# Root tables set by hand, gv normalisation in two steps, and a new order of products, banks and transposes in a decoder trunk on 8 cores

### What is the reference?

```python
DEPTH, D_MODEL, WINDOW, CHUNK, D_FF = 2, 1024, 128, 128, 2816      # 16 prompts of 2048, 128 samples of 8

def layer_norm(x, g, b):
    xf = x.astype(jnp.float32)
    mu = xf.mean(-1, keepdims=True)
    var = jnp.square(xf - mu).mean(-1, keepdims=True)
    return ((xf - mu) * lax.rsqrt(var + LN_EPS) * g + b).astype(x.dtype)

def token_mixer(x, ...):
    h = x @ w_in
    q, k, v, gu, gv, sb, sc, sh = jnp.split(h, offs, axis=-1)
    attn = swa_attend(...)           # exp of banded scores with ALiBi and sinks, 8 q heads on 2 kv heads
    gv = layer_norm(gv, gmlp_ln_g, gmlp_ln_b)
    vr = gv.reshape(B, N, Tc, GM_GROUPS, GM_GW)
    sv = jnp.einsum('gts,bnsgc->bntgc', jnp.tril(gmlp_ws), vr) + gmlp_bs
    gm = gu * sv.reshape(B, T, GM_W)
    cz, new_conv = causal_dwconv(sc * sh, mixconv_w, past)
    scv = sb * cz
    gates = jax.nn.sigmoid(x @ w_gate + b_gate).reshape(B, T, 3, D_MODEL)
    merged = (gates[:, :, 0] * (attn @ p_attn) + gates[:, :, 1] * (gm @ p_gmlp)
              + gates[:, :, 2] * (scv @ p_conv))
    return merged @ w_o, ...

def conv_ffn(x, prompt, past, w_up, conv_w, conv_b, w_down):
    c, new_past = causal_dwconv(x @ w_up, conv_w, past)
    a, g = jnp.split(c + conv_b, [D_FF], axis=-1)
    return (jax.nn.silu(g) * a) @ w_down, new_past

for l in range(DEPTH):               # prompts and samples alike
    xp = layer_norm(ALPHA * xp + token_mixer(xp, ...), ln1_g[l], ln1_b[l])
    xp = layer_norm(ALPHA * xp + conv_ffn(xp, ...), ln2_g[l], ln2_b[l])
```

### Which lines change?

ScalarE's table sets are now loaded by hand, through `table`, where the needed set differs from the last one, and the square root is gone: both norms take exp(-0.5 ln(var + eps)) on ScalarE, in the set that also holds the attention's exponential, and VectorE's reciprocals fall away. The `gv` step is split: `gv` makes the matmul and the statistics, and a new step `gvn`, one projection column later, normalises. The spatial products `gm` stand behind the last gu column, two at a time. `take` gives a skipped bank only to parts "S" and otherwise goes strictly round. The last three transposes of a group of tiles stand between the first columns of part "A", in the mixer and in the ffn. The transposes of the sampled ffn state, `fsts`, come one column later, the last two behind the first down tiles. The exponentials of the attention tables, `tabE`, come after the first kv tiles. Renamed keys and waits that follow from this are left out.

```diff
 CTOK = NTILE * 128
+LN_EXP, SIGMOID, SILU = "natural_log_exp_and_others", "sigmoid_and_others", "silu_and_others"
 SPAN = {"A": (0, 512), "B": (512, 512), "AB": (0, 1024), "S": (1024, 128)}
...
     def take(self, s, n, freed):
-        if n == 1 and self.bank_hole is not None:
+        if s[-1] == "S" and self.bank_hole is not None:
             b = self.bank_hole
...
                 b = (b + 1) % 8
+            elif n == 2 and self.bank_hole in (b, b + 1):
+                self.bank_hole = None
             self.bank_next = (b + n) % 8
...
         o += [("tr", g, l, 0, t) for t in T[:4]]
-        o += [("fm", g, l, "q", c, "A") for c in range(4)] + [("fm", g, l, "k", 0, "A")]
-        o += [("tr", g, l, 0, t) for t in T2]
+        o += [("tr", g, l, 0, t) for t in T2[:-3]]
+        o += [("fm", g, l, "q", 0, "A"), ("fm", g, l, "q", 1, "A"), ("tr", g, l, 0, T2[-3])]
+        o += [("fm", g, l, "q", 2, "A"), ("fm", g, l, "q", 3, "A"), ("tr", g, l, 0, T2[-2])]
+        o += [("fm", g, l, "k", 0, "A"), ("tr", g, l, 0, T2[-1])]
         for p in P2:
...
         if (g, l) == (0, 0):
-            o += [("gpst", 0, 0), ("gpst_s", 0, 0)]
+            o += [("tabE",), ("gpst", 0, 0), ("gpst_s", 0, 0)]
         cols = [("gu", c) for c in range(4)] + [("sb", c) for c in range(4)]
         pr = []
+        gm = [("gm", g, l, t) for t in T]
         for n, (nm, c) in enumerate(cols):
-            if n == 7:
-                pr.append([("gv", g, l, T[-1]), ("gm", g, l, T[-1] - 2)])
+            gv = {7: T[7:-1] + [T[-1]]}.get(n, [])
+            for t in gv:
+                pr.append([("gvn", g, l, t - 1), ("gv", g, l, t)])
             pr.append([("fm", g, l, nm, c, p) for p in P])
-            if n < len(T) - 1:
-                pr.append([("gv", g, l, n)] + ([("gm", g, l, n - 2)] if n >= 2 else []))
+            if n > 0:
+                pr[-1] = [("gvn", g, l, n - 1 if n < 7 else T[-1])] + pr[-1]
+            if n >= 4:
+                pr[-1] += gm[2 * (n - 4):2 * (n - 4) + 2] if n < 7 else gm[6:7]
+            if n < 7:
+                pr.append([("gv", g, l, n)])
             if n == 3 and g == 0:
                 pr.append([("sck", g, l)])
-        pr[-1] += [("gm", g, l, T[-1] - 1)]
-        pr.append([("ucin", g, l)] + ([("ucin_s", g, l)] if g == 0 else []))
-        pr.append([("gm", g, l, T[-1])])
+        pr.append([("ucin", g, l)] + ([("ucin_s", g, l)] if g == 0 else []) + gm[7:])
         for c in range(4):
...
             o += [("tr", g, l, 1, t) for t in T[:4]]
-            for p in ["A"] + P2:
+            o += [("tr", g, l, 1, t) for t in T2[:-3]]
+            o += col(J[0], "a", "A") + col(J[0], "g", "A") + [("tr", g, l, 1, T2[-3])]
+            o += col(J[1], "a", "A") + [("tr", g, l, 1, T2[-2])]
+            o += col(J[1], "g", "A") + [("tr", g, l, 1, T2[-1])]
+            o += self.glu(g, l, J[0], "A")
+            for p in P2:
                 for j in J[:2]:
...
                         o += col(j, w, p)
-                    if p != "A" and j == J[1]:
-                        o += self.glu(g, l, J[0], p)
-                if p == "A":
-                    o += self.glu(g, l, J[0], p)
-                    o += [("tr", g, l, 1, t) for t in T2]
+                o += self.glu(g, l, J[0], p)
             late = [(J[1], "A")] + [(J[1], p) for p in P2]
...
             late = [(J[1], p) for p in P]
-        if g == 0:
-            o += [("fsts", g, l, 6 * hf)]
+        states = [("fsts", g, l, 6 * hf)] if g == 0 else []
         for n in range(2, 9):
...
                 o += col(j, "a", p)
+            o, states = o + states, []
             for jj, p in late:
...
             if g == 0 and n % 2 == 1:
-                o += [("fsts", g, l, 6 * hf + n // 2)]
+                states = [("fsts", g, l, 6 * hf + n // 2)]
         if g == 0:
...
             o += col(J[9], "a", p)
+            o, states = o + states, []
             for jj, pp in late:
...
             late = [(J[10], p)]
-            if p == "S":
-                o += [("fsts", g, l, 6 * hf + 4), ("fsts", g, l, 6 * hf + 5)]
         self_late = sum([self.glu(g, l, jj, pp) for jj, pp in late], [])
...
         o += [("dn", g, l, hf, 0, 0)] + late + [("dn", g, l, hf, 1, 0)]
+        if g == 0:
+            o += [("fsts", g, l, 6 * hf + 4), ("fsts", g, l, 6 * hf + 5)]
         prev = None
...
+    def table(self, e, name):
+        if self.act_set != name:
+            e.preload_act_table_set(name)
+            self.act_set = name
     def act(self, e):
...
             if k == "init":
+                self.table(e, LN_EXP)
+            elif k == "tabE":
+                s = ("init",)
                 for i in range(2):
...
                     e.wait_ge(*dm("tab%d" % i).at(s))
+                    self.table(e, LN_EXP)
                     e.activation(self.Es[i], self.tw(4 + i), AF.Exp).then_inc(*sg("act_E").up(s + (i,)))
...
                             e.wait_ge(*sg("pe_pv").at(("pv", g, l, t - 2)))
+                        self.table(e, LN_EXP)
                         e.activation(self.tb[:, (t % 2) * 4 + gI * 2 + ci, :], ps[:, self.bank[u], :], AF.Exp,
...
                     e.wait_ge(*sg("pe_pv").at(("pv", g, l, 6)))
+                    self.table(e, LN_EXP)
                     e.activation(self.tb[:, gI * 2 + (k == "sa1"), :], ps[:, self.bank[u], :], AF.Exp,
...
             elif k == "gv":
-                _, g, l, t = s
                 e.wait_ge(*sg("dve_gst").at(s))
-                st = self.gvst[:, t % 4, :]
-                e.activation(st[:, 14:15], st[:, 13:14], AF.Sqrt, bias=EPS, scale=1.0).then_inc(*sg("act_gsq").up(s))
-                if t == 8:
+                st = self.gvst[:, s[3] % 4, :]
+                self.table(e, LN_EXP)
+                e.activation(st[:, 14:15], st[:, 13:14], AF.Ln, bias=EPS, scale=1.0).then_inc(*sg("act_gln").up(s))
+                e.wait_ge(*sg("act_gln").at(s))
+                e.activation(st[:, 15:16], st[:, 14:15], AF.Exp, bias=0.0, scale=-0.5).then_inc(*sg("act_gsq").up(s))
+            elif k == "gvn":
+                s = ("gv",) + s[1:]
+                if s[3] == 8:
                     e.wait_ge(*sg("dve_gv").at(s))
...
                 dst = self.gt_s(u % 5) if pt == "S" else self.wide(u % 5)[:, t0:t0 + n]
+                self.table(e, SIGMOID)
                 e.activation(dst, self.pss(self.bank[s], n), AF.Sigmoid,
...
                 e.wait_ge(*sg("act_sqr").at(s))
-                e.activation(st[:, 3:4], st[:, 2:3], AF.Sqrt, bias=EPS, scale=1.0 / D).then_inc(*sg("act_sq").up(s))
+                self.table(e, LN_EXP)
+                e.activation(st[:, 3:4], st[:, 2:3], AF.Ln, bias=EPS, scale=1.0 / D).then_inc(*sg("act_lnv").up(s))
+                e.wait_ge(*sg("act_lnv").at(s))
+                _, g, l, which, t = s
+                if not (l == 0 and which == 0):
+                    e.wait_ge(*sg("act_ln").at(("xadd", g, l, 0, t) if which else ("xadd", g, l - 1, 1, t)))
+                e.activation(self.rstd[:, t:t + 1], st[:, 3:4], AF.Exp, bias=0.0, scale=-0.5).then_inc(*sg("act_sq").up(s))
             elif k == "xadd":
...
                 c = self.c_buf(v)
+                self.table(e, SILU)
                 e.activation(c, c, AF.Silu).then_inc(*sg("act_silu").up(s))
...
                 e.bn_aggr(st[:, 12:14], st[:, 0:6]).then_inc(*sg("dve_gst").up(s))
-                e.wait_ge(*sg("act_gsq").at(s))
-                e.reciprocal(st[:, 15:16], st[:, 14:15]).then_inc(*sg("dve_grc").up(s))
+            elif k == "gvn":
+                s = ("gv",) + s[1:]
+                _, g, l, t = s
+                P = ps[:, self.bank[s], :]
+                st = self.gvst[:, t % 4, :]
                 if t == 0:
...
                 e.wait_ge(*sg("dve_gvm").at(s))
-                e.wait_ge(*sg("dve_grc").at(s))
+                e.wait_ge(*sg("act_gsq").at(s))
                 if t == 8:
...
                 xr = self.x_tok[:, t, :]
-                e.wait_ge(*sg("act_sq").at(("lst",) + s[1:]))
                 rs = self.rstd[:, t:t + 1]
-                if not (l == 0 and which == 0):
-                    pv = ("xadd", g, l, 0, t) if which else ("xadd", g, l - 1, 1, t)
-                    e.wait_ge(*sg("act_ln").at(pv))
-                e.reciprocal(rs, st[:, 3:4]).then_inc(*sg("dve_rs").up(s))
+                e.wait_ge(*sg("act_sqr").at(("lst",) + s[1:]))
                 if t == 0:
...
                 e.scalar_tensor_tensor(xr, xr, st[:, 1:2], self.lnbc[:, 0, :], ALU.add, ALU.mult).then_inc(*sg("dve_lnm").up(s))
-                e.wait_ge(*sg("dve_rs").at(s))
+                e.wait_ge(*sg("act_sq").at(("lst",) + s[1:]))
                 e.wait_ge(*sg("dve_lnm").at(s))
...
```

More of the change, by code:

```diff
@@ L73, in __init__ @@
         self.bank_hole = None
+        self.act_set = None
         self.declare()
@@ L1081, in number @@
                 self.col_at.append(s[:-1])
```

(7 more changed lines are left out.)

### What did one profiled run look like?

How to read it: one execution, slowest core, us unless ns; L and a number is a source line. 1 busy time by engine, 2 the same in 40 slices (tenths; PEclk the granted TensorE clock), 3 DMA queues, 4 the chain that set the end, 5 groups by cost and what they waited for, 6 DMA issues and landing times.

```text
span 4739.1 us, 73341 instructions; the slowest of 8 cores (4703.1 to 4739.1 us)
## 1 busy us (share of the span) xinstructions
PE 4287.0 (90%) x22842; PEld 2033.0 (43%) x22842; DVE 2738.2 (58%) x3807; ACT 1947.6 (41%) x3286; POOL 972.1 (21%) x1246
## 2 busy tenths in 40 slices
PE   6898988888888899989999899989999799989998
PEld 3454444444344344444444344444444344444444
DVE  2547464636565646655556647555556547555557
ACT  4325344424444325452445326452345425353344
POOL 0002220101320005310152004210042004411053
PEclk8898898899999999989999999999999899999999
DMA  7377353356354222212234122202233122211221
GB/s 158 86 178 154 73 132 69 82 124 161 94 116 127 79 97 85 69 45 89 89 109 134 45 105 85 70 28 78 92 107 116 50 88 89 92 42 68 100 75 67
DMA packets 114529, 443.92 MB, mean 94 GB/s; under 512 B 21386, under 2 KB 31154, under 8 KB 91058
## 3 DMA queue, kind: packets, MB, share of 16 engines
q0 software_dynamic: 65552, 295.98, 23.4%
q1 hardware_dynamic: 48610, 143.25, 9.0%
HBM read 429.55 MB, written 95.62 MB: 111 GB/s over the span
## 4 chain that ended last, share of the span: by engine, by line
PE 73%; DVE 10%; issue 8%; ACT 4%; DMA 3%; DVEq 0%; SPq 0%; POOL 0%; ACTq 0%; POOLq 0%
PE ps L634 48%; PE ps L804 12%; PE ps L658 7%; PE ps L787 2%; DVE x_tok L1154 1%; DVE x_tok L1432 1%; DMA wr<-wpk 1%; DVE tw L1452 1%; ACT xT L911 1%; DVE tb L1220 1%; DVE gvst L1253 1%; DVE tw L1264 1%; PE ps L607 1%; PE ps L680 1%; DMA tw<-tabs 1%
## 5 line engine op out<-in xcount | busy, mean ns | idle before, releaser
L634 PE MATMUL ps<-xT,wr 128*128 128x512 bf16 (+1 forms) x12816 | 2722.3, 372 | 217.0 <-ACT xT L911 87.0
L634 PEld LDWEIGHTS ps<-xT,wr 128*128 128x128 bf16 x12816 | 1217.5, 100 | 1642.9 <-issue 413.8
L1031 ACT ACTIVATE tw<-ps,prm 128x1024 f32<-128x1024 f32 (+1 forms) x448 | 457.1, 1021 | 711.9 <-PE ps L634 705.9
L1452 DVE SCALAR_TENSOR_TENSOR tw<-ps,prm,tw 128x1023 f32<-128x1023 f32 (+1 forms) x448 | 471.4, 1052 | 379.3 <-ACT upc L1051 179.2
L804 PE MATMUL ps<-ar 128*128 128x512 bf16 x2904 | 654.2, 387 | 6.5 <-ACT stg L995 5.5
L1007 ACT ACTIVATE tb<-ps,prm 128x1024 bf16<-128x1024 f32 (+1 forms) x200 | 215.9, 1079 | 726.6 <-PE ps L634 726.5
L1561 POOL TENSOR_TENSOR ar<-tw 128x1024 bf16<-128x1024 f32 (+1 forms) x224 | 423.6, 1893 | 373.2 <-ACT tw L1061 184.6
L1454 DVE SCALAR_TENSOR_TENSOR tw<-ps,prm,tw 128x1022 f32<-128x1022 f32 (+1 forms) x448 | 471.6, 1053 | 48.2 <-DVE tw L1452 1.8
L1518 POOL DMA_DIRECT2D wr<-wscr x198 | 110.2, 557 | 1643.4 <-PE ps L658 714.2
L804 PEld LDWEIGHTS ps<-ar 128*128 128x128 bf16 x2904 | 286.3, 99 | 356.4 <-issue 48.1
L658 PE MATMUL ps<-ar,wr 128*128 128x512 bf16 (+1 forms) x1728 | 382.7, 361 | 0.0
(11 more groups left out here) (171 smaller groups left out, 3412.5 us busy)
## 6 DMA issues: line engine op xcount, KB each, us to landing
wr<-wscr POOLq DMA_DIRECT2D x108, 1024.0 KB, 5.4
wr<-wscr POOLq DMA_DIRECT2D x72, 768.0 KB, 4.5
wr<-wpk POOLq DMA_DIRECT2D x36, 1024.0 KB, 10.8
wscr<-wr SPq DMA_DIRECT2D x36, 1024.0 KB, 4.4
wr<-wpk POOLq DMA_DIRECT2D x24, 768.0 KB, 7.3
wscr<-wr SPq DMA_DIRECT2D x24, 768.0 KB, 4.2
ar<-wdscr POOLq DMA_DIRECT2D x12, 1536.0 KB, 8.6
x_tok<-xp SPq DMA_DIRECT2D x32, 512.0 KB, 5.1
```

The source lines that it names most:

```text
L634: r = e.matmul(ps[:, b + h // 512, 0:m], lhsT=W[:, kc, c0:c0 + 128], rhs=self.xT[:, kc, t0 + h:t0 + h + m], start=(kc == 0), stop=(kc == 7))
L1031: e.activation(c, P, AF.Identity, bias=self.p_fcb(l, col), scale=self.p_fcw(l, 2, col)).then_inc(*sg("act_up").up(s))
L1452: e.scalar_tensor_tensor(c[:, 1:n], P[:, 0:n - 1], w1, c[:, 1:n], ALU.mult, ALU.add).then_inc(*sg("dve_tap1").up(s))
```

### What were the times without the change?

| | before |
|---|---|
| time, median of 3 runs | 4725.72 us (4723.72 to 4798.91) |
| the profiled execution | 4740.71 us |
| its span, slowest core (of 4703.1 to 4739.1 us) | 4739.1 us |
| TensorE busy | 4287.0 us (90%) |
| VectorE busy | 2738.2 us (58%) |
| ScalarE busy | 1947.6 us (41%) |
| GpSimd busy | 972.1 us (21%) |
| mean granted TensorE clock, cores 0 to 7 | 0.955 to 0.966 |
| chain that ended last | PE 73%, DVE 10%, issue 8%, ACT 4%, DMA 3% |

### What happened to the run time?

Run time went down by 5.1%.

| | before | after |
|---|---|---|
| time, median | 4727.2 us, 4 runs (4723.72 to 4798.91) | 4537.51 us, 4 runs (4482.26 to 5189.79) |
| ratio after / before, 95% interval | | 0.9486 (0.9467 to 0.9504) |
| the profiled execution's span | 4739.1 us | 4480.7 us |
| TensorE busy | 4287.0 us (90%) | 4172.3 us (93%) |
| VectorE busy | 2738.2 us | 2717.3 us |

Two of the four runs of after were disturbed and stand outside the ratio; the other two took 4482.26 and 4482.91 us. The forecast was 4550 us with a range of 4465 to 4655.

What follows compares the result with a forecast made beforehand. TensorE, busy 90% of the span, was taken to bound the kernel. 4725.7 - 50 (state transposes) - 40 (transposed activations) - 12 (start) - 75 (mixers) - 20 (clock) + 22 (banks, gv hold) gave about 4550 us, range 4465 to 4655.

Steps and rivals of the forecast that it cites:

- TensorE's stops in the mixers: In eight mixer passes, about 186 us of TensorE idle time; one table set, split gv and later products take off 75.
- The clock: Whole kernel: fewer TensorE pauses mean fewer stretches at the lower clock, 20 us off.
- The split of gv: Mixers: gv in two helps remove VectorE's stop behind each gv tile; part of the 75 us, no size of its own.
- The late products: Mixers: later spatial products no longer meet VectorE before gu is there; part of the 75 us, no size of its own.
- The strict turn of the banks: Single banks stay unused beside pairs, leaving output and down tiles two in flight; with gv's longer hold, 22 us lost.
- the longer hold: Mixers: the split gv holds its bank longer; a loss within the 22 us given back.
- The state transposes: Sampled ffn state: 59.0 us in 24 waits for the last column's copy; a further column between takes off 50.
- The transposes between first columns: Matmuls' waits for transposed activations, about 65 us in 16 besides the start; last transposes between first columns take off 40.
- The start: Kernel start: a 21.8 us wait while ScalarE first waits for the exponential tables; exponentiating them later takes off 12.

### Why was the prediction right, and where its terms were not?

The forecast was 4550 us, 176 us less; the change brought about 243 us less (ratio 0.9486, about 4483 us). Direction and range held; the time lies 67 us under the forecast and 18 us inside the range. The main cause of the outcome is the new way to take the root: square root and reciprocal replaced by ln and exp from the table set that the attention's exponential uses. With it undone alone, the changed kernel took 4625 to 4641 us (0.9805), and the eight mixers 1271 us, as before the change (1267), in place of 1131. With it done alone, the old kernel took 4595 and 4603 us (0.9733), and its mixers 1146 us. The idle terms of the forecast come to 155 us net (50 + 40 + 12 + 75 less 22), and TensorE's idle time fell by 154 us, from 447 to 293. That nearness is luck: of the five terms one was right in size, and the others missed in both directions, as told below.

**TensorE's stops in the mixers, set at 75 us of idle time: right in size.** Their idle time fell from 250 to 169 us, 81 us. The causes named on ScalarE and VectorE, table loads and a stop of VectorE behind each gv tile, were right: 140 table loads became 33, and 66 waits of VectorE for the root, 90.2 us, were gone. The prediction counted a load of 1.28 us and 1.68 us of wait for the root side by side, but the 1.68 us hold the load; the root itself took 0.20 us. The wait of TensorE that it named, on the gv bank, did not fall: 55.7 us before, 55.8 us after. What fell in the mixers are the waits on the exponential (22.4 to 2.1 us) and on the bank of the spatial product (37.5 to 5.4 us). The new roots alone took the wait on the gv bank to 39.8 us; with the strict turn of the banks added it was 11.9 us, and in the changed kernel with gv in one step 3.1 us: the split gave it back. (The strict turn alone took it to 9.9 us too, but there the wait on the product's bank rose to some 60 us.) The runs add what the prediction had not said. Before, the gv bank was freed by an operation that stood in VectorE's queue behind the reciprocal, though it needs only the mean. With ln and exp no operation on VectorE stands between the mean and that one, so ScalarE is out of the bank's path.

**The clock, set at 20 us: the term that was mis-sized most.** TensorE spent 350 us at half clock before and 178 after; half of 172 us is 86 us. It followed the idle time. The mixers alone went from 217 to 101 us at half clock. The prediction had read 0.97 and 0.93 in two windows and did not carry them over eight passes. At those clocks 100 us hold 3 + 7 = 10 us at half clock, so eight such stretches hold 80 us, worth 40 us. That leaves out the passes with the sample tile, where a mixer held some 50 us at half clock, and all other stages.

**The split of gv, counted among the gains: wrong.** With the normalisation put straight behind the statistics again, and all else as changed, the kernel took 4437 us (0.939), 45 us less than the changed one. The step that failed is that the split removes a stop of VectorE behind the statistics. That stop came from the square root in another set and the reciprocal ahead of the freeing operation. Once they are gone, a later normalisation only holds the bank: it was free 5.0 us behind the start of the statistics, and 1.9 us without the split. Nor did the split hide the old root: with square root and reciprocal put back in the changed kernel, VectorE still waited 36.3 us for the root, and TensorE 115.7 us for the gv bank.

**The late products, counted among the gains: a gain, as measured beside the split.** With them among the gu columns again, and the rest as changed, the kernel took 4583 us in one run, 59 us more in the mixers. VectorE waited 29.0 us for the last gu column there, eight times, and not at all in the changed kernel; TensorE's wait on the gv bank, which VectorE frees, went from 55.8 to 120.5 us. The old kernel has the wait for gu once in a pass, and TensorE behind it:

```profile
2625.14 0.69 DVE L1294 TENSOR_TENSOR tw<-ps,gbias 128x512 f32<-128x512 f32 x1 [6.01 <-ACT ar L926]
...
2626.09 1.89 PE L680 MATMUL ps<-wr,xT 128*128 128x512 bf16 x8 [1.68 <-DVE tw L1294]
```

**The strict turn of the banks, set at a loss of 22 us together with the longer hold: wrong in sign.** Alone it gave 0.9912, some 42 us less, and the longer hold of the gv bank cost the 45 us of the split, so by these two runs the pair was worth about nothing and not a loss of 22. The output projections fell from 279 to 245 us in the run with it alone and in the changed kernel alike. A single-bank transpose no longer took the bank that VectorE's sum still read (21.6 us of wait before), and two tiles in flight proved enough: the idle time of the output projections went from 23 us to none. It also took 52 us from the mixers, and cost 31 us in the first ffn halves and 16 us in the merges; in the changed kernel neither loss is seen. There the merges even fell by 20 us. A merge of a pass with the sample tile either stops about 15 us, on 22 waits for a bank still in use, or not at all: one of the two did before, both with the strict turn alone and with the products early, none in the changed kernel. That this hangs on the bank at which the turn arrives is read from these runs; none moved the turn alone.

**The state transposes, set at 50 us: gone, but mostly given back.** Their 59.0 us of waiting ended. Yet the ffn of the two passes with the sample tile got only 24 us shorter (686 to 663 us), some 7 of them by the transposed activations (an estimate from the passes without that tile). Other waits of TensorE grew by as much as went: for a norm from nothing to 20.9 us, for a load of sampled state from 3.2 to 19.7, for the staging copy from 5.5 to 17.1, and for the banks of the sample tile's columns from 23.7 to 34.4 us, 60 us in all. One of them can be followed. The last two transposes now stand behind the first down tiles, where ScalarE must copy them into a staging buffer whose last store hasn't left. Before, the same wait of ScalarE was 16.5 us; now, with squares of the norm behind it in its queue:

```profile
685.61 3.78 SPq L1726 DMA_DIRECT2D fcs<-stg  x4
688.17 0.36 ACT L1023 COPY stg<-ps 32x256 f32<-32x256 f32 x1 [24.99 <-DMA fcs<-stg]
...
690.21 1.28 DVE L1467 SCALAR_TENSOR_TENSOR x_tok<-x_tok,lnst,lnbc 128x1024 f32<-128x1024 f32 x1 [24.70 <-ACT tb L1043]
...
693.21 1.01 PE L619 MATMUL ps<-identb,tb 128*128 128x128 bf16 x8 [20.53 <-DVE tb L1476]
```

SyncE issues the store only behind 16 small loads of the next layer's parameters, ScalarE stands 25.0 us, VectorE 24.7 us, and TensorE 20.5 us. That wait is seen in the trace; no run took it out, so what it costs in the end is not measured.

**The transposes between first columns, set at 40 us: about three quarters.** TensorE's waits for transposed activations, without the one at the start, fell from 65.2 to 36.2 us, by 29. In the six passes without the sample tile the first ffn half went from 519 to 498 us, lower clock included. The stop of 6.95 us became two of 1.95 and 2.25 us:

```profile
2341.47 4.00 PE L634 MATMUL ps<-xT,wr 128*128 128x512 bf16 x9 [6.95 <-ACT xT L911]
```

```profile
1680.37 3.61 PE L646 MATMUL ps<-xT,wr 128*128 128x512 bf16 x16 [1.95 <-ACT xT L933]
...
1691.03 29.30 PE L646 MATMUL ps<-xT,wr 128*128 128x512 bf16 x135 [2.25 <-ACT xT L933]
```

What is left is a latency at both ends: the first column needs tile 4's transpose now, and the next part waits for the last tile's copy.

**The start, set at 12 us: nothing.** The 21.8 us behind the exponential of the tables went, but the next transpose, now ahead of the first column, waits for its rows from memory:

```profile
37.34 1.01 PE L619 MATMUL ps<-identb,tb 128*128 128x128 bf16 x8 [18.21 <-DMA tb<-xp]
...
43.44 1.01 PE L619 MATMUL ps<-identb,tb 128*128 128x128 bf16 x8 [5.09 <-DMA tb<-xp]
44.24 5.53 PE L646 MATMUL ps<-xT,wr 128*128 128x512 bf16 x16
```

The first column began at 44.2 us after and at 40.6 us before, on the cores shown. A wait had been taken for the last thing before a transfer that was later still.

The table sets bear out the main cause. The Trainium skill, "ScalarE: Activation LUTs", section "Table sets: the hidden batching unit", says that exp and sqrt lie in different sets, while one set holds both exp and ln. The traces agree: 50 loads stood at the line of gv's root and 55 at that of the attention's exponential, and the hand-loaded kernel has 33 in all.

### What carries over to other kernels?

A small function in the middle of another engine's chain can cost far more than its own time: 66 roots of 0.20 us stood beside 105 table loads of 1.28 us, 135 us on an engine busy 41%, and the new roots alone, in both norms, made the kernel some 125 us shorter, nearly all of it in the mixers. Ask first what a bank's release really needs (here the mean) and put that ahead of everything that waits; postponing the step that frees it cost 45 us here. Price a stop on TensorE with the half clock that follows it, and judge the parts of a compound change one by one: here one part cost 45 us inside a gain of 243.

### What did the runs show of the hardware?

The records of the changed kernel have two levels of the granted clock, 1.00 and 0.50 (2.4 and 1.2 GHz). Three other traces hold 0.81 as well, on some of their cores: the kernel before for 139 and 142 us, the products early for 152 and 156 us, the strict turn alone for 238 to 370 us. The stop of nearly 7 us in the first ffn half came with 6.8 us at half clock in each of the six passes without the sample tile; with the stop cut into 1.95 and 2.25 us, 0 to 3.4 us were left. On the core shown the half clock began while TensorE stood, at 2339.4 us, and ended at 2346.3 us, 4.8 us behind the stop. The mean clock of 6.8 us behind that stop, and that of the same place after:

```profile
2341.50:2348.30 6.80, 6.80 (x21) 2.63 (x22) 1.50 (x2) 1.54 (x4) 0.26 (x2) 0.65 0.01 2
```

```profile
1691.00:1698.00 7.00, 6.97 (x33) 3.23 (x34) 5.04 (x8) 4.30 (x8) 2.80 (x9) 1.00 0.01 2
```

The matmuls show it too: 21 in 6.8 us, and 33 in 7.0. The Trainium skill, "TensorE: Matmul & The Clock Gate", section "What's actually happening", describes a gate that passes half or all of the pulses by how busy the engine has been. The levels 0.50 and 1.00 agree with it; the 0.81 of these traces stands beside them.

A switch of the table set cost 1.28 us and nothing besides: before the change the load began at 2602.11 us, 0.02 us behind the end of the root. The Trainium skill, "ScalarE: Activation LUTs", section "What ACT_TABLE_LOAD costs", has about 1283 ns for the load and about 1380 ns for a drain beside it. The first agrees with this trace; no such drain is seen here, and the measurement decides.
